# float32r tiles for the transposes of keys, queries and values in the delta rule of a prompt

### Which function is being tuned?

```python
def gated_delta_rule(q, k, v, g, beta, state):
    ...
    qc, kc, vc = to_chunks(q), to_chunks(k), to_chunks(v.astype(f32))
    gc = jnp.cumsum(to_chunks(g), axis=-1)
    bc = to_chunks(beta)
    decay = jnp.where(incl, jnp.exp(jnp.where(incl, gc[..., :, None] - gc[..., None, :], 0.0)), 0.0)
    kb = kc * bc[..., None]
    lmat = jnp.where(strict, jnp.einsum('nbhid,nbhjd->nbhij', kb, kc) * decay, 0.0)
    tmat = lax.linalg.triangular_solve(eye + lmat, eye, left_side=True, lower=True, unit_diagonal=True)
    u = jnp.einsum('nbhij,nbhjd->nbhid', tmat, vc * bc[..., None])
    w = jnp.einsum('nbhij,nbhjd->nbhid', tmat, kb * jnp.exp(gc)[..., None])

    def step(S, xs):
        q_i, k_i, u_i, w_i, g_i, dec_i = xs
        v_new = u_i - jnp.einsum('bhcd,bhde->bhce', w_i, S)
        att = jnp.einsum('bhid,bhjd->bhij', q_i, k_i) * dec_i
        o = jnp.einsum('bhcd,bhde->bhce', q_i * jnp.exp(g_i)[..., None], S) + jnp.einsum('bhij,bhje->bhie', att, v_new)
        g_last = g_i[..., -1:]
        S = S * jnp.exp(g_last)[..., None] + jnp.einsum('bhcd,bhce->bhde', k_i * jnp.exp(g_last - g_i)[..., None], v_new)
        return S, o
    ...

def odd_layer(h, conv_buf, state, norm_g, w_in, conv_w, a_log, dt_bias, o_g, w_out):
    ...
    q = l2_norm(q.reshape(B, L, DN_HEADS, DN_KEY_DIM)) * (DN_KEY_DIM ** -0.5)
    k = l2_norm(k.reshape(B, L, DN_HEADS, DN_KEY_DIM))
    ...
    o, new_state = gated_delta_rule(q, k, v, g, beta, state.astype(f32))
```

### Which lines change?

The ring of keys (all but each tenth window, which stays in a float32 tile loaded earlier), the queries and the values become tiles of type float32r. The DMAs write the same words into them, through a view as float32. A float32r copy of the identity is made by VectorE, and TensorE waits for it once, ahead of stage E's first instruction. The transposes of these tiles run in float32r, and write PSUM through a float32r view; every other reader takes a float32 view of the same words. The transpose of the outputs (`turn_out`) stays in float32.

```diff
-        k_ring = sb("k", [P, KR - 1, U, P])
-        q, v = (sb(n, [P, 2, U, P]) for n in ("q", "v"))
+        k_ring = sb("k", [P, KR - 1, U, P], F32R)
+        q_r, v_r = (sb(n, [P, 2, U, P], F32R) for n in ("q", "v"))
+        ident_r = sb("ident_r", [P, P], F32R)
+        q = q_r[:, :, :, :].bitcast(F32)
...
-            return early.k_first[:, u, :] if w % KR == 0 else k_ring[:, w % KR - 1, u, :]
+            return early.k_first[:, u, :] if w % KR == 0 else k_ring[:, w % KR - 1, u, :].bitcast(F32)
...
-                sp.dma_start(v[:, w % 2, :, :], strip(2, w)).then_inc(s_qv[w % 2], 16)
+                sp.dma_start(v_r[:, w % 2, :, :].bitcast(F32), strip(2, w)).then_inc(s_qv[w % 2], 16)
...
             pe.wait_ge(early.s_in, n_early)
+            pe.wait_ge(s_idr, 1)
...
                 for u in range(U):
-                    mm = pe.transpose(p_a[:, us(u)], k(w, u), ident[:, :])
+                    if w % KR == 0:
+                        mm = pe.transpose(p_a[:, us(u)], k(w, u), ident[:, :])
+                    else:
+                        mm = pe.transpose(p_a[:, us(u)].bitcast(F32R), k_ring[:, w % KR - 1, u, :], ident_r[:, :])
                 mm.then_inc(s_tk, 1)
...
-                    mm = pe.transpose(p_c[:, us(u)], q[:, w % 2, u, :], ident[:, :])
+                    mm = pe.transpose(p_c[:, us(u)].bitcast(F32R), q_r[:, w % 2, u, :], ident_r[:, :])
...
-                    mm = pe.transpose(p_a[:, us(u)], v[:, w % 2, u, :], ident[:, :])
+                    mm = pe.transpose(p_a[:, us(u)].bitcast(F32R), v_r[:, w % 2, u, :], ident_r[:, :])
...
             dve.wait_ge(early.s_in, n_early)
+            dve.tensor_copy(ident_r[:, :], ident[:, :]).then_inc(s_idr, 1)
```

More of the change, by code:

```diff
@@ L2208, in stage_e @@
         s_nm, s_uz = sem("level_masked"), sem("uf_zeroed")
-        s_tz = sem("t_out_zeroed")
+        s_tz, s_idr = sem("t_out_zeroed"), sem("ident_rounded")
         s_x, s_gm, s_y, s_ut = ([sem(f"{n}{i}") for i in range(2)] for n in ("g_product", "g_ready", "ut_product", "ut_ready"))
```

### What does the profiler show before the change?

The page is one execution under the profiler, slowest core; times in us unless marked ns, Lnnn a source line. Parts: engine busy times, 40 slices in busy tenths (PEclk is TensorE's granted clock), DMA queues, the critical chain, the costliest instruction groups (busy, mean ns, idle before and its releaser), DMA issues. The chain is left out here.

```text
span 3116.5 us, 56439 instructions
## 1 busy us (share of the span) xinstructions
PE 2900.7 (93%) x21173; PEld 2496.3 (80%) x21173; DVE 1579.3 (51%) x2503; ACT 1204.9 (39%) x2961; POOL 771.7 (25%) x1153
## 2 busy tenths in 40 slices
PE   8999999979999989999699999999976999887999
PEld 6787899958878867755599999998966888775866
DVE  5562134058888954321356555561126777765252
ACT  6421111169999944422311212111224666653000
POOL 2330000046666632222000000000024665641020
PEclk9999999989999989999799999999988999998999
DMA  4443111182440157899511212212234556535233
GB/s 146 128 142 109 41 49 42 55 200 70 100 99 23 38 183 231 252 328 310 181 62 62 82 62 74 70 62 66 83 107 109 134 140 156 133 105 169 95 110 123
DMA packets 402586, 368.81 MB, mean 118 GB/s; under 512 B 83108, under 2 KB 326769, under 8 KB 397189
## 3 DMA queue, kind: packets, MB, share of 16 engines
q1 hardware_dynamic: 386489, 329.96, 35.8%
q0 software_dynamic: 10240, 33.56, 3.3%
q10 hardware_dynamic: 5616, 2.08, 0.4%
HBM read 250.86 MB, written 114.84 MB: 117 GB/s over the span
## 5 line engine op out<-in xcount | busy, mean ns | idle before, releaser
L1876 PE MATMUL D_ps_y<-D_xT_hi,D_w_hi 128*128 128x416 f32 x1280 | 453.5, 354 | 10.1 <-DVE D_xT_lo L2081 10.1
L1877 PE MATMUL D_ps_y<-D_xT_lo,D_w_hi 128*128 128x416 f32 x1280 | 449.5, 351 | 0.0
L1878 PE MATMUL D_ps_y<-D_xT_hi,D_w_lo 128*128 128x416 f32 x1280 | 449.0, 351 | 0.0
L1050 DVE TENSOR_TENSOR_SCAN B_left<-B_ps_z,B_left,B_one 128x512 f32<-128x512 f32 (+3 forms) x272 | 289.9, 1111 | 19.2 <-ACT B_ps_z L1011 16.9
L1098 POOL TENSOR_TENSOR B_a<-B_take,B_left 128x512 f32<-128x512 f32 (+3 forms) x272 | 256.1, 959 | 140.9 <-PE B_ps_a L963 81.3
L1876 PEld LDWEIGHTS D_ps_y<-D_xT_hi,D_w_hi 128*128 128x128 f32 x1280 | 240.8, 188 | 12.9 <-issue 10.2
L1878 PEld LDWEIGHTS D_ps_y<-D_xT_hi,D_w_lo 128*128 128x128 f32 x1280 | 240.9, 188 | 3.2
L1877 PEld LDWEIGHTS D_ps_y<-D_xT_lo,D_w_hi 128*128 128x128 f32 x1280 | 241.5, 189 | 2.0
L1009 ACT ACTIVATE B_take<-B_ps_z,B_bias 128x512 f32<-128x512 f32 (+3 forms) x320 | 209.0, 653 | 25.1 <-PE B_ps_z L953 18.0
L948 PE MATMUL B_ps_z<-B_qk 128*128 128x128 f32 (+3 forms) x928 | 192.1, 339 | 21.5 <-DVE B_bias L1036 20.8
L1011 ACT ACTIVATE B_ps_z<-B_ps_z,B_bias 128x512 f32<-128x512 f32 (+3 forms) x320 | 201.4, 630 | 0.0
(11 more groups left out here) (452 smaller groups left out, 6563.7 us busy)
## 6 DMA issues: line engine op xcount, KB each, us to landing
scratch_strips<-D_out SPq DMA_DIRECT2D x32, 1040.0 KB, 4.7
scratch_turned<-A_turned SPq DMA_DIRECT2D x64, 256.0 KB, 3.0
D_w_raw<-in_w_in_odd SPq DMA_DIRECT2D x32, 512.0 KB, 5.9
B_qk<-scratch_turned SPq DMA_DIRECT2D x30, 384.0 KB, 11.5
scratch_mixT<-A_gate SPq DMA_DIRECT2D x8, 1040.0 KB, 3.9
D_xT_lo<-scratch_xT SPq DMA_DIRECT2D x5, 1664.0 KB, 16.0
A_x<-in_x_prompt SPq DMA_DIRECT2D x16, 512.0 KB, 4.2
C_pg_held<-in_cache_k SPq DMA_DIRECT2D x32, 256.0 KB, 3.5
```

What stands on the lines that cost most here:

```text
L1050: dve.tensor_tensor_scan(buf[:, hh, at:at + w][:, ::-1], p_z[n % Z][:, 0:w][:, ::-1], one[:, 0:1].to_broadcast([P, w]), buf[:, hh, at + w: ...
L1876: pe.matmul(dst, w_hi[:, slot, k, :], xT_hi[:, k, cols], start=(k == 0), stop=False)
L1877: pe.matmul(dst, w_hi[:, slot, k, :], xT_lo[:, k, cols], start=False, stop=False)
L1878: mm = pe.matmul(dst, w_lo[:, slot, k, :], xT_hi[:, k, cols], start=False, stop=(k == KC - 1))
```

### What were the times without the change?

| | |
|---|---|
| time, median of 3 runs | 3113.25 us (3109.99 to 3114.04) |
| span of the profiled execution | 3116.5 us |
| TensorE matmul (PE) busy | 2900.7 us, 93% |
| TensorE weight load (PEld) busy | 2496.3 us, 80% |
| VectorE (DVE) busy | 1579.3 us, 51% |
| ScalarE (ACT) busy | 1204.9 us, 39% |
| GpSimd (POOL) busy | 771.7 us, 25% |
| first and last turn of the queries | 2357.8 and 2808.6 us |

### Did it help?

Run time stayed within half a per cent, up by 0.41%.

The changed kernel is slower: 3127.64 us (median of 6 runs, 3119.43 to 3133.95) against 3113.64 us (6 runs) for the kernel before. The ratio is 1.0041, with a 95% interval of 1.0024 to 1.0059.

What follows compares the result with a forecast made beforehand. It took TensorE's unwaited path from the values' turn to the next block product as the bound: 4 to 5 us saved there, plus about 1 us, minus 0.3 us, about 5 us less: 3108 us, between 3101 and 3116 us.

Steps and rivals of the forecast that it cites:

- making these two groups shorter only makes the waits longer: Stage E, keys' and queries' transposes: TensorE already waits 0.47 and 0.16 us for VectorE there, so shortening them gains nothing.
- The gain: Stage E, values' turn, where TensorE runs without a wait: 0.03 to 0.04 us for each of 128 transposes, some 4 to 5 us.
- About 1 us more: Slots ahead of the first window, where the keys' turn is part of a chain: about 1 us saved.
- The price of the start: Copy of the identity and TensorE's wait for it: 0.3 us lost.
- The named way to the other side: Values' transposes paced by a 46 ns longer weight load: up to 6 us lost, 3119 us; slower by over 0.2%: 0.09.

### Why was the prediction wrong?

The forecast was 3108 us, 5 us faster, by shorter transposes of the values; the change made the kernel 0.41% slower (3127.64 against 3113.64 us). The cause is TensorE's clock in stage E, where TensorE waits for other engines again and again. With the transposes of keys and queries in float32r the clock spends longer at 1.2 GHz: in the profiled executions its mean in the slots ahead of the first window fell from 0.73 to 0.52, and in the 442 us behind them from 0.96 to 0.92. The two stretches grew by 6.2 and 13.7 us, and 18.4 of these 19.9 us are TensorE's own busy time for the same matmuls. (The profiled execution of the changed kernel is its slowest; the medians differ by 14.0 us.)

**The step that failed** is "making these two groups shorter only makes the waits longer", said of the four transposes of keys and the four of queries in each slot. The waits did get longer, from 0.47 to 0.58 us behind the keys' turn and from 0.16 to 0.28 us behind the queries', and at full clock that costs nothing: a slot that runs at full clock from end to end takes 13.99 us with and without float32r in these two groups. But the prediction took the clock as given, and it fell. The page of before held a sign of it, two slices of the clock at 8 tenths where stage E begins. With keys and queries back in float32 and only the values in float32r, the kernel took 3118.16 us at a mean clock of 0.969, that of the kernel before; with all three in float32r it took 3127.64 us at 0.961.

**Less work alone lowers the clock, but it does not explain the whole fall.** The kernel before, all in float32, with half of the transposes of keys, queries and values simply left out, became slower too (3121.15 us, ratio 1.0021, 1.0010 to 1.0032), and its mean clock fell from 0.969 to 0.962. So there was less work on TensorE, a shorter slot at full clock (13.83 us instead of 14.04 us), and yet a longer execution. But this run takes 0.66 us of TensorE's time out of a slot, float32r in the three groups only 0.36 us, and the clock fell about as far. The gap is wider for keys and queries alone: half of them left out, in float32, shortens the two groups by 0.44 us together, and the clock fell to 0.966; turning them in float32r shortens them by 0.24 us, and the clock fell from 0.969 (values alone in float32r) to 0.961. And with two float32 transposes added behind the four of each float32r group, which makes a group 0.79 us long instead of the 0.66 us of before, the clock was 0.967, still 0.002 short. So float32r lowers the clock by more than the time that it saves accounts for. Why it does, and how the loss divides between the two, no run shows.

The time follows the clock in the runs of one and the same kernel as well: of the six runs of the changed kernel the two at a clock of 0.964 and 0.965 took 3119 and 3122 us, the three at 0.958 to 0.960 took 3130 to 3134 us.

The Trainium skill, "TensorE: Matmul & The Clock Gate", section "Part 1: The HAM clock gate", puts it so: "the default state is throttled, and activity releases the throttle." The traces agree: behind a wait of 2.6 to 2.8 us for VectorE the clock is at 0.50, and it came back to 1.00 later in the kernel that had less for TensorE to do. The same page's section "HAM oscillation — how this bites in real kernels" tells of a loop whose waits bring the lower clock back in each round; here each fourth slot, in which VectorE ends its solving of small blocks, holds a stretch at the lower level in five of seven cases in the trace before and in six of seven after.

**The gain was mis-sized.** 0.03 to 0.04 us for each transpose of values made 4 to 5 us. The pace did improve by about that much, from 0.66 to 0.54 us for a group of four, but the product behind it gave 0.07 of the 0.12 us back, and a slot at full clock went from 14.04 to 13.99 us: 0.05 us in 32 slots, under 2 us. About 1 us more was to come from the slots ahead of the first window; no run shows it, and in the profiled executions that stretch went from 82.1 to 88.3 us.

**The price of the start was mis-sized too, and did not matter.** It was put at 0.3 us. TensorE's first transpose came 2.9 us after the stage's first instructions, since the copy was queued behind VectorE's other opening instructions. The kernel before with this copy and wait alone took 3116.35 us (ratio 1.0003, 0.9991 to 1.0015): no difference that can be told.

**The named way to the other side was not it.** A longer weight load was feared (189 ns in the float32r matmuls of stage B). In the trace after, the loads of the values' transposes take 144 ns, 143 ns before.

### What carries over to other kernels?

Where TensorE waits often, its work in the waiting stretches may not be free to take away: in this kernel it also held the clock up. Before work is cut from such a stretch, look at the granted clock there; if it is already below 1, a saving that only lengthens a wait can lose more than it gives, and the test is to leave the work out altogether and see whether the kernel gets slower. A change of type can cost the clock more than the time it saves suggests. It is best tried first on the one group that lies on the path (here the values alone, which kept the clock but gained nothing: 3118.16 us), and it is judged by the mean clock of its runs beside their times.

### What did the runs show of the hardware?

- A 128x128 transpose in float32r lasts 251 ns in the median, in float32 273 ns; four in a row take 0.54 and 0.66 us. At 1.2 GHz the queries' group took 0.75 us in float32r (at 2530.11 us) and 1.11 us in float32 (at 2521.97 us).
- The first float32 product behind float32r transposes took longer to its follower's start, 1.06 us instead of 0.99 us. With two float32 transposes between them, as in the run that filled up all three groups, its eight matmuls lasted 1.06 us as before the change, not 1.12 us. Why, no run shows.

The rows of the transposes of values (duration ns min/median/max, first and last start, forms), after and then before:

```profile
L2402 PE MATMUL E_ps_a<-E_ident_r,E_v x128: 244/251/367, 2359.9 to 2832.3; 128*128 128x128 f32 x128
```

```profile
L2396 PE MATMUL E_ps_a<-E_ident,E_v x128: 272/273/473, 2361.8 to 2812.1; 128*128 128x128 f32 x128
```
